# FFN weight panels of a hybrid decoder step: one transfer per panel, or one per two panels

## What was changed

In the four FFN stages two neighbouring panels are loaded by one transfer into slots 0 and 1, or 2 and 3, of the ring. It waits for one more panel's matmuls than the load of the first panel of the two did (panel n-3 in place of n-4), since it also writes the second slot. Both conversions wait on the one semaphore of the pair. Bytes, conversions and matmuls stay the same.

```diff
+PAIRED = ("gu0", "dn0", "gu1", "dn1")
...
+            def load_two(name, i, k):
+
+                first, count, blocks = ST[name]
+                sp.wait_ge(S("mm_done"), first + 4 * i + k - 2)
+                two = io["p_" + name][ds((4 * i + k) * P, 2 * P), :].rearrange("(a p) n -> p a n", p=P)
+                sp.dma_start(raw[:, k:k + 2, 0:blocks * P], two).then_inc(S(f"w_in{k}"), 16)
+
             def loads(name, lo=0):
                 with sp.Fori(lo, ST[name][1] // 4) as i:
-                    for k in range(4):
-                        load(name, i, k)
+                    if name in PAIRED:
+                        load_two(name, i, 0)
+                        load_two(name, i, 2)
+                    else:
+                        for k in range(4):
+                            load(name, i, k)
...
             def cast(first, i, k, blocks):
 
                 kk, ii = k % 4, i + k // 4
-                act.wait_ge(S(f"w_in{kk}"), 16 * (ii + first // 4 + 1))
+                two = first >= ST["gu0"][0] or (first == ST["xo"][0] and k >= 4)
+                act.wait_ge(S(f"w_in{kk - kk % 2 if two else kk}"), 16 * (ii + first // 4 + 1))
                 act.activation(whi[:, kk % 2, 0:blocks * P], raw[:, kk, 0:blocks * P], ACT.Copy).then_inc(S("w_hi"), 1)
```

## What the kernel has to compute

```python
x = x + mixer(rmsnorm(x))          # FoX and GLA heads, one combined projection
x = x + cross_attn(rmsnorm(x))     # 4 heads over 256 memory tokens
x = x + swiglu(rmsnorm(x), ...)    # below
y = rmsnorm(x)

def swiglu(h, w_gate, w_up, w_down):
    return (jax.nn.silu(h @ w_gate) * (h @ w_up)) @ w_down
```

## Baseline

| quantity | value |
|---|---|
| device time, median of 3 | 1843.51 us |
| span of the profiled execution | 1838.9 us |
| TensorE matmul busy | 1581.3 us (86%) |
| VectorE busy | 1037.4 us (56%) |
| ScalarE busy | 631.3 us (34%) |
| chain that ended last, TensorE's share | 62% |
| transfers of gate and up panels | 88 |
| transfers of down panels | 64 |

### Its profile

One profiled execution on the slowest core, in us unless ns is written; L12 is line 12 of the kernel. 1 busy time (PEld: TensorE's weight loads), 2 busy tenths in 40 slices (PEclk: granted clock), 3 DMA queues, 4 the chain that ended last, 5 costly groups with the idle time before them and its releaser, 6 DMA issues.

```text
span 1838.9 us, 33832 instructions
## 1 busy us (share of the span) xinstructions
PE 1581.3 (86%) x12263; PEld 1455.3 (79%) x12263; DVE 1037.4 (56%) x3203; ACT 631.3 (34%) x730; POOL 242.0 (13%) x379
## 2 busy tenths in 40 slices
PE   5999989783966667879777699999999999999996
PEld 4999868772743444569756699999999999999996
DVE  5557858567685887464663544444344444444444
ACT  5333313222241331333343344444233333333332
POOL 1000122121212222212103300000000000000332
PEclk9999989886977757789878799999999999999998
DMA  7456899886968688564342244554455554554553
GB/s 271 175 190 246 328 348 402 335 347 211 324 201 314 205 299 287 205 258 182 115 138 76 93 179 180 182 181 175 141 178 189 192 180 179 181 181 141 180 181 117
DMA packets 88612, 390.28 MB, mean 212 GB/s; under 512 B 9144, under 2 KB 22208, under 8 KB 66640
## 3 DMA queue, kind: packets, MB, share of 16 engines
q1 hardware_dynamic: 39824, 233.98, 35.4%
q0 software_dynamic: 39376, 143.15, 21.4%
q10 hardware_dynamic: 9328, 12.13, 1.9%
HBM read 379.13 MB, written 10.10 MB: 212 GB/s over the span
## 4 chain that ended last, share of the span: by engine, by line
PE 62%; DVE 14%; DMA 5%; issue 4%; ACT 2%; POOLq 1%; POOL 0%; DVEq 0%; ACTq 0%
PE bank L1388 18%; PE bank L1389 18%; PE bank L1390 18%; DVE page L933 4%; DMA page<-vc_dram 3%; DVE wlo L834 2%; DMA page<-kc_dram 2%; PE bank L1492 2%; ACT whi L492 1%; PE bank L1583 1%; DVE hl L873 1%; DMA g_s<-s_dram 1%; DMA nb<-mem_fm_dram 1%; DVE nb L888 1%; DVE g_dd L1099 0%
## 5 line engine op out<-in xcount | busy, mean ns | idle before, releaser
L1388 PE MATMUL bank<-hh,whi 128*128 128x264 f32 (+1 forms) x2688 | 779.3, 290 | 40.4 <-DVE hl L873 21.3
L1389 PE MATMUL bank<-hl,whi 128*128 128x264 f32 (+1 forms) x2688 | 770.9, 287 | 0.0
L1390 PE MATMUL bank<-hh,wlo 128*128 128x264 f32 (+1 forms) x2688 | 770.0, 286 | 0.0
L834 DVE TENSOR_TENSOR wlo<-raw,whi 128x2048 fp32r<-128x2048 f32 (+1 forms) x232 | 491.8, 2120 | 405.4 <-ACT whi L492 405.1
L492 ACT ACTIVATE whi<-raw 128x2048 fp32r<-128x2048 f32 (+1 forms) x232 | 410.4, 1769 | 837.8 <-PE bank L1390 833.7
L1388 PEld LDWEIGHTS bank<-hh,whi 128*128 128x128 f32 x2688 | 516.4, 192 | 55.0 <-issue 35.3
L1389 PEld LDWEIGHTS bank<-hl,whi 128*128 128x128 f32 x2688 | 517.0, 192 | 0.7 <-issue 0.7
L1390 PEld LDWEIGHTS bank<-hh,wlo 128*128 128x128 f32 x2688 | 514.1, 191 | 0.0
L933 DVE CUSTOM_DVE_ANT_0 page<-page,qb 128x128 f32<-128x128 f32 x1024 | 225.6, 285 | 70.8 <-DMA page<-kc_dram 52.4
L1388 PE MATMUL bank<-f_hi,whi 128*128 128x264 f32 x704 | 202.5, 288 | 7.5 <-DVE f_lo L1364 7.5
L1390 PE MATMUL bank<-f_hi,wlo 128*128 128x264 f32 x704 | 201.7, 287 | 0.0
(11 more groups left out here) (247 smaller groups left out, 1057.0 us busy)
## 6 DMA issues: line engine op xcount, KB each, us to landing
raw<-p_gu_dram SPq DMA_DIRECT2D x88, 1024.0 KB, 4.8
page<-kc_dram POOLq DMA_DIRECT2D x128, 512.0 KB, 6.2
page<-vc_dram POOLq DMA_DIRECT2D x128, 512.0 KB, 6.3
raw<-p_dn_dram SPq DMA_DIRECT2D x64, 704.0 KB, 4.1
raw<-p_fox_dram SPq DMA_DIRECT2D x24, 1024.0 KB, 4.8
raw<-p_gla_dram SPq DMA_DIRECT2D x24, 1024.0 KB, 7.7
raw<-p_out_dram SPq DMA_DIRECT2D x16, 1024.0 KB, 4.9
raw<-p_mem_dram SPq DMA_DIRECT2D x8, 1024.0 KB, 8.3
```

What stands on the lines that cost most here:

```text
L834: tt(wlo[:, k % 4, 0:blocks * P], raw[:, k % 4, 0:blocks * P], whi[:, k % 2, 0:blocks * P], ALU.subtract).then_inc(S("w_split"), 1)
L1388: mm(out, blk(whi, k % 2, b), rh, start=start, stop=False)
L1389: mm(out, blk(whi, k % 2, b), rl, start=False, stop=False)
L1390: return mm(out, blk(wlo, k, b), rh, start=False, stop=stop)
```

## Measured

New time over old: 1.0267, so slower.

| | before | after |
|---|---|---|
| device time, median of 4 runs each | 1841.68 us | 1892.08 us |
| lowest and highest | 1837.41 to 1845.65 | 1886.35 to 1894.19 |
| span of the profiled execution | 1838.9 us | 1890.5 us |

The ratio is 1.0267, with a 95% interval of 1.0244 to 1.0291: slower by about 50 us. The forecast was 1871 us with a range of 1853 to 1905. The sign and the place were right, and the size was 28 us where 50 us were measured. The 1843.51 us that stood for the kernel before ahead of the prediction were the median of its first three runs; here a fourth is counted.

What follows compares the result with a forecast made beforehand. TensorE was taken to bound the FFN; 22 gate/up turns at 0 to 0.6 us and 16 down turns at 1.0 to 1.5 us add 16 to 37 us, likeliest about 28, giving 1871 us, range 1853 to 1905.

Steps and rivals of the forecast that it cites:

- Fewer transfers save nothing: FFN: transfers wait for TensorE and the engines' share is only 0.52, so fewer transfers save nothing on the path.
- One gap per four panels: FFN ring of two halves: a too-long turnaround costs its excess once per four panels, 16 to 37 us together.
- The landing of a pair: FFN loads: 7.0 or 7.7 us for 2048 KB of gate/up, 5.6 or 6.1 us for 1408 KB of down.
- The hand-overs: FFN ring turnaround: 0.3 us allowed on top of landing, conversion and split.
- A lowered clock behind the small gaps: TensorE in the FFN: small gaps could lower the clock, adding some 2 us per gap; holds up the upper end.
- The strongest way to no loss: FFN down loads: if 1408 KB land within 4.7 us, both turnarounds fit and time stays near 1844 us.

## Afterwards

### Why the prediction was right in kind and too small

**Main cause.** The kernel became 2.7% slower (1892.08 against 1841.68 us) because the first panel of each pair is asked for one panel later and is also held until the second has landed. The ring of four slots thereby becomes a ring of two halves: a half must be loaded, converted and split while TensorE works through the other. In one gate/up turn of the trace after, that took 12.37 us against 11.6 us of matmuls. It needs both delays. The kernel before, timed beside the following three, took 1843.04 us. With only the first load of each pair issued one panel later it took 1844.4 us, and with only the first conversion held until the second panel had landed 1843.71. With both, still one transfer per panel, it took 1883.93. So 41 of the 50 us come from these two together. The remainder, 8 to 9 us, belongs to joining the two panels in one transfer. It is the difference between two batches of runs, each set against its own runs of before (1.0215 and 1.0267, with intervals that do not overlap), and the stages of the two traces differ by the same 8 us.

**Fewer transfers save nothing: right.** Before, TensorE was busy without a gap inside the stages of the FFN, and no conversion waited for a load. There was no cost of transfers on the path to remove. The Trainium skill, "DMA: Bandwidth & Descriptors", section "Bandwidth", advises to batch transfers to 1 MiB and more for at least 75% of the peak. The trace agrees that the larger transfer is better per byte (2048 KB in 7.6 us against 1024 KB in 4.8), and the time shows that rate was not what this kernel lacked. A gate/up panel was 1 MiB already. The Trainium skill, "Perfetto Trace Analysis", section "DMA Optimizations", says that where the DMA engines are generally idle, splitting into smaller transfers may let the whole finish sooner. Here they were about half busy (0.52 in a stretch of gate/up panels before), and the runs agree in direction: with the same two delays, two transfers took 1883.93 us where the joined one took 1892.08.

**One gap per four panels: right.** While TensorE waits for a late half, the other half's load is already under way, so its turn fits. The trace has 45 waits of TensorE for a split in the FFN's 38 groups of four panels. In some groups both halves are late and share the loss.

**The landing of a pair: right, at the upper end.** There were two estimates. The slope between the two single sizes gave 7.0 us for 2048 KB and 5.6 for 1408. A rate of 356 GB/s gave 7.7 and 6.1; these come out as the landing of one panel plus the second panel's bytes at that rate (2048 KB at 356 GB/s alone would be 5.9). Measured were 7.6 and 6.0. The lower ones were wrong, and taking the middle put the sum some 8 us too low (22 turns at 0.25 us and 16 at 0.15). The fit in the Trainium skill, "DMA: Bandwidth & Descriptors", section "Anatomy of one DMA — SWDGE (gpsimd) path", of 2.0 us plus bytes at 436 GB/s, would give estimates of 6.8 and 5.3 us. It was made for another issuing path, and the measurement decides against it here.

**The hand-overs: mis-sized, the largest single term.** The prediction allowed 0.3 us for all that is neither landing nor conversion nor split. In the gate/up turn of the trace after it is about 0.7 us. The load goes out at 1201.62, 0.35 us after the other half's first matmul has started (1201.27), since the last matmul of its own half (1201.15, 0.28 us long) has to end first. From the end of the split to the first matmul it is 0.24 us. The distance between the first two matmuls behind the gap is 0.20 us instead of 0.12. Between landing and cast there is next to nothing: this load landed after 7.9 us, above the median of 7.6, and the cast started 7.89 us after the issue. A down turn (its load at 1342.87) has 0.34 us before its load, 0.13 us behind the split and 0.10 us at the second matmul, about 0.6 together.

From the added time of the stages, a gate/up turn lost 0.8 to 1.0 us on average where 0 to 0.6 were forecast, and a down turn about 1.5, the top of the 1.0 to 1.5 forecast. Over 22 and 16 turns that makes 20 + 24 = 44 us in place of 28. By the figures above the hand-overs come to some 14 us (22 turns at 0.4 us too little and 16 at 0.3) and the landings to some 8. Together that is more than the 16 us that were missing, so the split between the two is rough. It counts the first group of each stage as a turn like the others, which in the trace it is not.

**The change of stage: left out.** The prediction let pairs of one kind alone take turns and put nothing at the changes between stages. At the start of the second gate/up stage a 2048 KB load stands behind two down panels, 7.95 us of matmuls. TensorE waited 3.35 us where it had waited 0.48, and then ran 26 matmuls in 6 us at half clock, together about 6 us. With that stage's first two panels loaded one by one, the wait was 0.48 us and the clock 1.00. The medians, 1886.95 against 1892.20 us, agree with that price, but their ranges overlap.

**A lowered clock behind the small gaps: mostly not.** The prediction priced this at some 2 us per gap and kept it for the upper end. Of the gaps that the change made, only the 3.35 us wait was followed by half clock in the profiled run, and that cost about 3 us of work. The mean granted clock was 0.909 against 0.908 before.

**The strongest way to no loss: refuted.** It asked for the 1408 KB of two down panels to land within 4.7 us, and they took 6.0.

### What to carry to other kernels

When a ring's slots are loaded in groups, count the groups and not the slots. A load's full turnaround (issue, landing of the whole group, the first conversion and split, and 0.6 to 0.7 us of hand-overs here) has to fit in the work that the other groups hold, and at a change of stage in the work of the smaller kind. Before merging transfers, look in the trace for an engine that waits for loads or for their issue; here there was none, and merging had nothing to give back. This ring could absorb one delay of a panel's matmuls (5.8 us in gate/up, 4.0 us in down) for nothing, and lost 2% to two of them.

### What the runs showed of the hardware

- **One 2048 KB transfer handed over later than two of 1024 KB.** The two were issued 0.5 us apart, and the second landed 7.3 us after the first issue, the median of 44 pairs. The joined transfer landed after 7.6 us, the median of 44. The joined one writes two slots per partition, and whether its size or its pattern makes the difference was not tried.
- **Two transfers of one queue were served nearly in order.** The first landed 4.7 us after its issue, much as it does when it is alone (median 4.8), though the second followed 0.5 us behind and landed 6.8 us after its own issue.
- **What TensorE had waited before the clock fell varied between runs.** In the profile of the kernel after, a wait of 1.77 us left the granted clock at 1.00, and so did one of 2.33 us in the run with both delays and one transfer per panel. In the run with the first pair of the second gate/up stage loaded one by one, two waits of 1.87 and 1.89 us in the down stages were each followed by 5 us at a mean of 0.68 or 0.69. First the kernel after, then that run:

```profile
1334.00:1340.00 6.00, 5.57 (x46) 5.58 (x47) 2.17 (x3) 0.95 (x2) 0.00 (x0) 1.00 0.62 233
```

```profile
1327.34 0.38 PE L1409 MATMUL bank<-f_hi,whi 128*128 128x264 f32 x1 [1.87 <-DVE wlo L855]
```

```profile
1328.00:1333.00 5.00, 5.00 (x31) 5.00 (x31) 1.08 (x1) 0.00 (x0) 0.00 (x0) 0.68 0.57 235
```

The 31 matmuls in the last row would be 41 at 1.00, which costs 1.2 us. So the lowered clock is a real price of such gaps, but a small and irregular one here.
